# Layer 0's modulation vector as one-column f32 products of TensorE, with a new order of the first steps

### What is the reference?

```python
cs = jax.nn.silu(c)                                    # (8, 1024)
for l in range(2):
    mod = (cs @ ada_w[l] + ada_b[l])[:, None, :]       # ada_w[l]: (1024, 6144) f32
    sh1, sc1, g1, sh2, sc2, g2 = jnp.split(mod, 6, axis=-1)
    h = rmsnorm(x, norm1_g[l]) * (1.0 + sc1) + sh1     # x: (8, 2048, 1024) f32
    p = h @ w_in[l]
    y = ...                                            # three mixers: RG-LRU, HGRN2, RWKV-7
    x = x + g1 * (y @ w_out[l])
    h = rmsnorm(x, norm2_g[l]) * (1.0 + sc2) + sh2
    x = x + g2 * swiglu(h, ffn_w_gate[l], ffn_w_up[l], ffn_w_down[l])
```

### Which lines change?

- The host stores layer 0's `ada_w` tiles turned: in group `j` the partition is now the input index within a block of 128, and each of the 8 blocks of 128 columns is one stationary operand.
- `c` comes as 128 x 8 (`CC`, 4 KB) in place of a 128 x 1024 broadcast (`CB`, 512 KB), and silu is taken of that. The broadcast is still loaded for layer 1.
- TensorE computes each of the 48 groups as 8 accumulated f32 products of 128 x 128 by 128 x 1 into column `j` of PSUM bank 7. VectorE's 48 products of 128 x 1024 with their sums are gone; it adds the bias from PSUM, in three parts as before.
- In the start TensorE runs 10 groups, the first block's norm product, and then 6 groups. A tile is reloaded when TensorE, no longer VectorE, is done with it.
- The tick lists of steps 0 to 2 are in another order. One wait is added on VectorE in steps 1 to 3.

```diff
 START_0 = (
-    "ci*5 ab ci*2 ab*3 ci*3 ab ci*7 norm*2 ab b2 cp ab b2*2 cp*2 ab b2*2 cp ab*3 cp ab a2*2 ab a2 b2*2 ab b2*3 a2 "
+    "ab ci*6 ab ci*4 ab ci*2 ab ci ab ci*3 norm*2 ci ab cp ab b2*3 cp b2*2 ab cp ab cp ab*2 cp a2 ab a2 ab b2*2 "
...
 START_1 = (
-    "ada scan ci scan ab ci ab scan ab ada scan*2 ci scan*2 ab ci ab*2 ada scan*2 ab scan ab ci ab ci ada scan ci "
+    "scan ada ci ab scan*2 ci scan ab scan ci ada scan ada ab*2 ci ada ab scan ab scan ci scan ab scan*2 ada ci "
...
 START_2 = (
-    "ab ada*2 ci*2 scan ada scan*4 ab ci ab ada ab*3 ada ci ab scan ci scan*2 ada scan ab scan*3 ada ab scan*2 "
+    "ada*4 ci ab ci ab scan*4 ci ab*2 ada ab scan*2 ab ci*2 ab ada ci scan*2 ab scan ab*2 scan*4 b2 ada b2 ci ada "
...
+    def ada_group(pe, j):
+        pe.wait_ge(*ada_sig(j).of(j))
+        for k in range(8):
+            last = pe.matmul(pb(7)[:, j:j + 1], AW[j % NAB][:, k * 128:k * 128 + 128], CC[:, k:k + 1], start=k == 0, stop=k == 7)
+        last.then_inc(*ada_pe.up("g", j))
...
     def tensor_program(eng):
         pe = HeldPe(eng)
         pe.wait_ge(*consts.of("pool"))
-        for _ in pe_norm(pe, 0):
-            pass
+        pe.wait_ge(*ada_act.of("c"))
+        for j in range(16):
+            ada_group(pe, j)
+            if j == 9:
+                for _ in pe_norm(pe, 0):
+                    pass
...
     def act_start(act):
-        act.wait_ge(*ld_crow.of())
-        act.activation(CB, CB, AF.Silu).then_inc(*ada_act.up("c"))
+        act.wait_ge(*ld_ccol.of())
+        act.activation(CC[:], CC[:], AF.Silu).then_inc(*ada_act.up("c"))
...
-        for j in range(16):
-            ada_group(dve, j)
-            if j in (3, 6, 9, 12):
-                next(norm)
+        for _ in range(4):
+            next(norm)
+        ada_part(dve, 15)
...
-    def ada_group(dve, j):
-        dve.wait_ge(*ada_sig(j).of(j))
-        w = AW[j % NAB]
-        dve.scalar_tensor_tensor(w, w, 1.0, CB, ALU.mult, ALU.mult, accum_out=MODR[0][:, j:j + 1]).then_inc(*ada_dve.up("g", j))
+    def ada_part(dve, j):
         if j in ADA_PARTS:
-            dve.wait_ge(*ada_dve.of("g", j))
-            ada_ready(dve, 0, j, 0)
+            dve.wait_ge(*ada_pe.of("g", j))
+            ada_ready(dve, 0, j, pb(7))
...
     def load_ada(eng, n):
         if n >= NAB:
-            eng.wait_ge(*ada_dve.of("g", n - NAB))
+            eng.wait_ge(*ada_pe.of("g", n - NAB))
...
+        if 1 <= s <= 3:
+            dve.wait_ge(*a_dve.of("y", s - 1))
```

More of the change, by code:

```diff
@@ L210 @@
 START_0 = (
-    "ci*5 ab ci*2 ab*3 ci*3 ab ci*7 norm*2 ab b2 cp ab b2*2 cp*2 ab b2*2 cp ab*3 cp ab a2*2 ab a2 b2*2 ab b2*3 a2 "
-    "b2*2 norm b2*3 cp b2 a2 b2 norm a2 b2*3 norm b2 a2 b2*3 norm*4 b2*2 norm b2*2 a2 norm a2*2 ")
+    "ab ci*6 ab ci*4 ab ci*2 ab ci ab ci*3 norm*2 ci ab cp ab b2*3 cp b2*2 ab cp ab cp ab*2 cp a2 ab a2 ab b2*2 "
+    "ab b2*2 a2 b2 a2 b2 cp b2*2 a2 b2 norm b2 a2 b2*3 norm a2 b2 norm b2 norm*2 b2*2 norm b2*2 norm*2 b2*3 a2 "
+    "norm a2*2 b2 ")
 START_1 = (
[4 rows of a table removed]
-    "norm out b2*2 a2 norm ada b2 a2 norm*2 b2 norm b2 norm out b2 out norm out ada b2 norm b2 ada out*3 b2 out "
-    "b2 norm a2*2 out ada out b2 a2 b2*2 ")
-START_2 = (
[5 rows of a table removed]
[6 rows of a table added]
+START_2 = (
[5 rows of a table added]
 STEP_ORDER = (
@@ L388, in emit @@
     crow_d = din("crow", [128, D])
+    ccol_d = din("ccol", [128, 8])
     ident_d = din("ident", [128, 64])
@@ L441, in emit @@
     EPS = tile("EPS", [128, 6])
+    CC = tile("CC", [128, 8])
     IDB = tile("IDB", [128, 64], BF16)
@@ L456, in emit @@
     XB = cut(FFN, HM * TF // 2, 3 * 8 * TB, "p (b f t) -> p b f t", b=3, f=8)
-    CB = FFN[:, 0:D]
     AW = [FFN[:, D * (i + 1):D * (i + 2)] for i in range(NAB)]
@@ L549, in by256 @@
         return ap.rearrange("p (a b) -> p a b", b=TB)
-    ld_cols, ld_cst, ld_crow = sig("ld_cols", 16), sig("ld_cst", 16), sig("ld_crow", 16)
+    ld_cols, ld_cst, ld_ccol = sig("ld_cols", 16), sig("ld_cst", 16), sig("ld_ccol", 16)
     ld_small, ld_gup = sig("ld_small", 16), sig("ld_gup", 16)
@@ L561, in emit @@
     consts, idbf, lay_act, lay_dve = sig("consts"), sig("idbf"), sig("layer_consts_act"), sig("layer_consts_dve")
-    ada_act, ada_dve, state0 = sig("ada_act"), sig("ada_dve"), sig("state_zeroed")
+    ada_act, ada_pe, ada_dve, state0 = sig("ada_act"), sig("ada_pe"), sig("ada_dve"), sig("state_zeroed")
     ld_fac, ld_x14, st_last = sig("ld_fac", 16), sig("ld_x14", 16), sig("st_last", 16)
@@ L1032, in pe_run, with pe_ada @@
         make = {"ab": pe_ab, "ci": pe_ci, "scan": pe_scan, "gu": pe_gu, "dh": pe_dh, "a2": pe_a2, "b2": pe_b2,
-                "cp": pe_cp, "out": pe_out, "norm": pe_norm, "gs": pe_gs, "ds": pe_ds}
+                "cp": pe_cp, "out": pe_out, "norm": pe_norm, "ada": pe_ada, "gs": pe_gs, "ds": pe_ds}
         weave(s, {n: make[n](pe, *a) if n in make else iter(range(ticks_of(n, a))) for n, a in plan(s).items()})
+    def ada_group(pe, j):
[3 more added lines that the diff above has]
+        last.then_inc(*ada_pe.up("g", j))
+    def pe_ada(pe, s):
+        n = 16 + sum(k for at_, k in ADA_GROUPS.items() if at_ < s)
+        for i in range(ADA_GROUPS[s]):
+            ada_group(pe, n + i)
+            yield
     def tensor_program(eng):
@@ L1519, in dve_start @@
             dve.tensor_scalar(DER[l][:, 0:2], DER[l][:, 0:2], -4.0, None, ALU.mult).then_inc(*lay_dve.up("nsp4", l))
-        dve.wait_ge(*ada_act.of("c"))
         norm = dve_norm(dve, 0)
-        for j in range(16):
-            ada_group(dve, j)
-            if j in (3, 6, 9, 12):
-                next(norm)
+        for _ in range(4):
+            next(norm)
+        ada_part(dve, 15)
         for _ in norm:
             pass
-    def ada_group(dve, j):
-        dve.wait_ge(*ada_sig(j).of(j))
-        w = AW[j % NAB]
-        dve.scalar_tensor_tensor(w, w, 1.0, CB, ALU.mult, ALU.mult, accum_out=MODR[0][:, j:j + 1]).then_inc(*ada_dve.up("g", j))
+    def ada_part(dve, j):
         if j in ADA_PARTS:
-            dve.wait_ge(*ada_dve.of("g", j))
-            ada_ready(dve, 0, j, 0)
+            dve.wait_ge(*ada_pe.of("g", j))
+            ada_ready(dve, 0, j, pb(7))
     def ada_half(dve, j, d):
@@ L1546, in ada_half, with ada_ready @@
             dve.wait_ge(*ada_dve.of("sum", j))
-            ada_ready(dve, 1, j, 1)
-    def ada_ready(dve, l, j, r):
+            ada_ready(dve, 1, j, MODR[1])
+    def ada_ready(dve, l, j, raw):
         a, b, o = ADA_PARTS[j]
-        dve.tensor_tensor(MOD[l][:, a:b], MODR[r][:, a:b], col(f"ada_b{l}", a, b - a), ALU.add).then_inc(*ada_dve.up("mod", l, a))
+        dve.tensor_tensor(MOD[l][:, a:b], raw[:, a:b], col(f"ada_b{l}", a, b - a), ALU.add).then_inc(*ada_dve.up("mod", l, a))
         if o is not None:
@@ L1559, in dve_ada @@
         for i in range(ADA_GROUPS[s]):
-            ada_group(dve, n + i)
+            ada_part(dve, n + i)
             yield
@@ L2141, in x_traffic @@
                 sp.dma_start(out=xf_part(q, k), in_=xpart(mid_d[q // (NQ // L)], q, k)).then_inc(*ld_xf.up(q, k))
-        sp.dma_start(out=CB, in_=crow_d).then_inc(*ld_crow.up())
+        sp.dma_start(out=CC[:], in_=ccol_d).then_inc(*ld_ccol.up())
         sp.dma_start(out=COLS[:], in_=cols_d).then_inc(*ld_cols.up())
@@ L2242, in make_in_maps @@
     f = lambda a: np.ascontiguousarray(np.asarray(a, np.float32))
-    ada = np.asarray(inp["ada_w"], np.float32).transpose(0, 2, 1).reshape(L, 48, 128, D)
+    ada = np.asarray(inp["ada_w"], np.float32).transpose(0, 2, 1).reshape(L, 48, 128, D).copy()
+    ada[0] = np.asarray(inp["ada_w"], np.float32)[0].reshape(8, 128, 48, 128).transpose(2, 1, 0, 3).reshape(48, 128, D)
     shared = {
@@ L2256, in make_in_maps @@
         m["crow"] = np.ascontiguousarray(np.broadcast_to(c[b], (128, D)))
+        m["ccol"] = np.ascontiguousarray(c[b].reshape(8, 128).T)
         maps.append(m)
```

### What does the profiler show before the change?

The page is one execution under the profiler, slowest core; times in us unless marked ns, Lnnn a source line. Parts: engine busy times, 40 slices in busy tenths (PEclk is TensorE's granted clock), DMA queues, the critical chain, the costliest instruction groups (busy, mean ns, idle before and its releaser), DMA issues.

```text
span 2346.8 us, 60381 instructions; the slowest of 8 cores (2313.1 to 2346.8 us)
## 1 busy us (share of the span) xinstructions
PE 2064.0 (88%) x23994; PEld 1320.9 (56%) x23994; DVE 1642.4 (70%) x3467; ACT 1276.7 (54%) x2698; POOL 100.8 (4%) x213
## 2 busy tenths in 40 slices
PE   0567575999999999999989999999999999999987
PEld 0455354656465555656555655656565655656666
DVE  4376868677796968677785958677786959675353
ACT  2454445565664746566655747565665647463231
POOL 1101011000000000000000000000000000000000
PEclk9777787999999999999999999999999999999999
DMA  9965999989789796969788786968447644645677
GB/s 246 241 180 135 264 182 166 217 195 241 217 209 284 196 249 196 248 180 259 213 219 244 175 226 147 251 175 253 119 153 220 199 145 130 202 160 162 203 222 258
DMA packets 213496, 480.09 MB, mean 205 GB/s; under 512 B 25840, under 2 KB 27632, under 8 KB 205296
## 3 DMA queue, kind: packets, MB, share of 16 engines
q1 hardware_dynamic: 198656, 407.00, 58.7%
q0 software_dynamic: 10384, 52.97, 15.2%
q10 hardware_dynamic: 4176, 16.25, 2.3%
HBM read 494.73 MB, written 78.12 MB: 244 GB/s over the span
## 4 chain that ended last, share of the span: by engine, by line
PE 54%; DVE 15%; ACT 14%; DMA 13%; issue 2%; SPq 2%; ACTq 0%; DVEq 0%; POOLq 0%
PE PS L111 54%; DMA wbf<-wbf 8%; ACT L83 4%; DVE FFN L94 3%; ACT E L83 2%; ACT RX L83 2%; DMA FFN<-xT 2%; DVE NST L94 1%; DVE RX L91 1%; ACT SG L83 1%; DMA FFN<-ada_w 1%; DVE NSQ L91 1%; SPq L2184 1%; ACT SQ L83 1%; DVE wbf L94 1%
## 5 line engine op out<-in xcount | busy, mean ns | idle before, releaser
L111 PE MATMUL PS<-H,wbf 128*128 128x512 bf16 (+1 forms) x3168 | 682.2, 360 | 51.2 <-ACT SG L83 33.7
L111 PE MATMUL PS<-HBF,wbf 128*128 128x256 bf16 x3456 | 430.4, 281 | 44.5 <-DMA wbf<-wbf 18.4
L111 PEld LDWEIGHTS PS<-H,wbf 128*128 128x128 bf16 x3168 | 283.6, 98 | 303.5 <-issue 58.7
L111 PEld LDWEIGHTS PS<-HBF,wbf 128*128 128x128 bf16 x3456 | 333.2, 100 | 112.7 <-issue 29.9
L111 PE MATMUL PS<-FFN,wbf 128*128 128x512 bf16 x1232 | 287.3, 379 | 0.0
L111 PEld LDWEIGHTS PS<-RX 64*64 64x64 bf16 x6144 | 127.5, 111 | 121.7 <-issue 66.6
L103 DVE CAST RX<-PS 128x384 bf16<-128x384 f32 (+1 forms) x160 | 82.7, 517 | 155.0 <-PE PS L111 155.0
L86 ACT CAST RX<-PS 128x384 bf16<-128x384 f32 (+1 forms) x160 | 71.5, 447 | 219.2 <-PE PS L111 219.2
L111 PE MATMUL PS<-RX 64*64 64x64 bf16 (+1 forms) x6144 | 161.7, 195 | 33.0 <-DVE RX L91 22.5
L111 PEld LDWEIGHTS PS<-FFN,wbf 128*128 128x128 bf16 x1232 | 117.0, 98 | 122.6 <-DVE FFN L94 1.4
L94 DVE SCALAR_TENSOR_TENSOR FFN<-PS,MOD,FFN 128x256 f32<-128x256 f32 (+1 forms) x248 | 140.0, 596 | 37.5 <-PE PS L111 33.2
(11 more groups left out here) (226 smaller groups left out, 3536.2 us busy)
## 6 DMA issues: line engine op xcount, KB each, us to landing
wbf<-wbf SPq DMA_DIRECT2D x1154, 256.0 KB, 6.8
wbf<-wts POOLq DMA_DIRECT2D x202, 256.0 KB, 8.6
wbf<-ada_w SPq DMA_DIRECT2D x96, 256.0 KB, 7.2
FFN<-ada_w ACTq DMA_DIRECT2D x27, 512.0 KB, 8.1
FFN<-ada_w SPq DMA_DIRECT2D x21, 512.0 KB, 13.0
xmid<-FFN SPq DMA_DIRECT2D x8, 1024.0 KB, 8.5
xend<-FFN SPq DMA_DIRECT2D x16, 512.0 KB, 13.0
XN<-xend SPq DMA_DIRECT2D x8, 1024.0 KB, 10.9
```

The costliest lines, as they stand in the source:

```text
L111: return self.on(self.eng.matmul(*a, **k))
```

### What were the times without the change?

| | us |
|---|---|
| time of the kernel, median of 3 runs (range) | 2342.55 (2340.5 to 2349.19) |
| the profiled execution's own time | 2348.41 |
| its span on the slowest core (core 5) | 2346.8 |
| TensorE busy (matmuls) | 2064.0, 88% |
| TensorE weight loads, beside the matmuls | 1320.9, 56% |
| VectorE busy | 1642.4, 70% |
| ScalarE busy | 1276.7, 54% |
| chain of work that ended last: TensorE / VectorE / ScalarE / DMA | 54% / 15% / 14% / 13% |

### Faster or slower?

The edit cost 1.8% of the run time.

The kernel after is slower: 1.0181 times the kernel before, 95% interval 1.0149 to 1.0213, which on 2342.55 us is 42 us. The median of its five runs is 2400.64 us; two of them are disturbed and left out of the comparison, and the other three are 2387.87, 2389.3 and 2400.64 us. The profiled execution took 2389.3 us, its slowest core 2387.8 us against 2346.8 us before.

The account below looks back on a forecast made before the run. Transfers were taken to set the pace ahead of step 0; in steps 1 and 2 no engine was full, VectorE nearest. 2342.5 - 3 (start) - 15 (VectorE) + 8 (TensorE) - 2 (clock, order) is about 2330 us, range 2306 to 2350.

Parts of the forecast that it names:

- The start: Ahead of step 0: one 512 KB load goes, first product waits for 4 KB, TensorE just keeps up; 3 us gained.
- The price of a group: On TensorE: eight f32 weight loads of 254 to 328 ns, with product 0.3 us each, 2.4 us a group.
- The charge of 8 us for TensorE's time on the chain: Steps 1 and 2: 32 groups, about 77 us, mostly fit TensorE's roughly 105 us idle of 300; 8 us lost.
- its strongest way to the other side: Steps 1 and 2: weight loads ahead of scan products cost 30 us, giving 2355 us; slower by over 0.5% had 0.17.
- A busier TensorE may hold the upper clock level longer: TensorE's clock stays high longer; together with the order's earlier start for transfers of 250 to 300 us, 2 us gained.
- VectorE's relief: Steps 1 and 2: VectorE loses 32 products, 38.5 us, of which an estimated 15 us lie on the chain; 15 us gained.
- The new order: Transfers of 250 to 300 us start earlier; together with TensorE's upper clock level held longer, 2 us gained.

### Why was the prediction wrong?

The forecast was 2330 us (2306 to 2350), slightly faster; the kernel became slower by 1.8% (about 42 us). The main cause: in steps 1 and 2 the one-column f32 products keep TensorE busy for 85.44 us from 150 to 400 us, in a program order where the scan stands behind them, and at a low clock: 0.59 in the mean of 200 to 300 us, against 0.74 before. With seven of the eight products of each of these groups left out the kernel took 1.0004 times the time before. A higher clock gives back about half of the loss: with 128 equal columns in each product, same weight loads, the ratio was 1.0100 (1.0077 to 1.0123) against 1.0198 (1.0175 to 1.0221) with one, on the same chip. On the six cores that then had 0.86 to 0.88, the first feed-forward product of step 3 came 34 us earlier than on the same cores with one column (446.7 against 481.0 us in the median), where the whole loss at that point is some 43 us (437.6 us before).

**The start, forecast 3 us faster: near in size by luck, wrong in its picture.** The prediction said that TensorE just keeps up with the tiles, at 2.4 us a group against the 2.1 us in which one arrives. It took 3.43 us a group, so that the 16 groups ended at 67.9 us, where VectorE's last product had ended at 53.0 us. Still the norm product of block 1 came 2.95 us earlier (139.70 against 142.65 us on the slowest cores, 1.3 us in the medians of the eight). In the chain of waits of both kernels a projection of step 0 is released by a weight transfer, at 100.57 us before and 97.48 us after, so the late groups were not what step 0 waited for last. But the gain belongs to the new order and not to the products: with the new order and VectorE's products that transfer's release came at 93.29 us and the norm product at 135.1 us in the median, earlier than in either kernel. On the chip of that run a kernel with the start of the kernel after had it at 136.9 us, so against VectorE's products those of TensorE lost about 2 us there.

**The price of a group, forecast 2.4 us: mis-sized.** The estimate took the 254 to 328 ns of an f32 weight load as the price of one product. But an f32 product leaves two weight load records and two matmul records, and their spans overlap, so the distance from one product to the next, and not the span of one record, is the price. Measured, a product takes 0.24 us at 2.4 GHz (1.95 us a group) and 0.43 us at 1.2 GHz (3.43 us). The total for steps 1 and 2, 77 us forecast and 85.44 measured, was off by less, as both levels occur. The Trainium skill, FP8 and Floating Point Precision, TensorE Precision Notes, says that true FP32 takes four passes, and TensorE: Matmul & The Clock Gate, LDWEIGHTS, gives a load as columns / 1.2 in ns: 107 ns for 128 columns, by which my estimate is 4 x 107 = 427 ns a product. The trace agrees at the lower level (429 ns: 34.30 us for 80 products). At the upper level it shows 244 ns, 61 ns a pass, and there the measurement decides.

**The charge of 8 us for TensorE's time on the chain: the step that failed.** The prediction set the 77 us against 105 us of idle time and let most of it vanish there. Idle time inside a scan is time between dependent steps; filling it with blocks of 2 to 3.5 us lengthens the steps. At 230.65 us in the kernel after, for one, a group of 3.17 us stands between two products of the scan. TensorE went to 88.09 busy us of 100 between 200 and 300 us, and pieces of it up to 19.52 us long stand unbroken in the chain, where the longest before was 5.90 us. Leaving out seven eighths of the products of steps 1 and 2 brought the ratio from 1.0181 (1.0198 when repeated) to 1.0004, 41 to 45 us: this is the price, at the clock they ran at, of what was charged at 8. The prediction named this as its strongest way to the other side, at 30 us and a time of 2355 us; the mechanism was that one, the size larger.

**"A busier TensorE may hold the upper clock level longer": wrong in direction.** TensorE got busier and its clock fell, from 0.74 to 0.59 between 200 and 300 us and from 0.78 to 0.73 between 150 and 400 us. Part of the first fall came with the new order: with it and VectorE's products the clock was 0.62 to 0.68 from 200 to 300 us, and 0.74 to 0.77 from 150 to 400 us. In the start it worked from 12.27 to 67.9 us without a pause and its groups kept the pace of 1.2 GHz; with 128 columns on the same weights they were at 2.05 us each from 25.64 us on. What the trace calls busy, weight loads for a single column, didn't raise the clock. The Trainium skill, TensorE: Matmul & The Clock Gate, What's actually happening, says that "the default state is throttled, and activity releases the throttle". The trace agrees where TensorE streams more: in the start of this kernel the pace stayed at that of 1.2 GHz, though the trace shows it busy, and in the start with 128 columns the groups reached the pace of 2.4 GHz. With 1, 64 and 128 columns the mean clock from 200 to 300 us on the slowest core of each was 0.59 (0.61 when repeated), 0.73 and 0.72, and with 128 columns 0.86 to 0.88 on six of eight cores. A low clock alone was not the cost either: with seven eighths of the products left out it was 0.65 and the time was as before the change. It costs most where TensorE is nearly full.

**VectorE's relief, forecast 15 us: not measured by itself.** The new order with VectorE's products took 1.0042 (1.0017 to 1.0066); with VectorE relieved and one eighth of TensorE's products in their place, 1.0004 (0.9972 to 1.0036). So the relief, net of the products in the start and of the 12.64 us of TensorE that were left in steps 1 and 2, is worth about 9 us, with intervals that overlap; 15 us is not excluded. It could not pay for the products: VectorE went from 82.42 to 46.51 busy us of 100 and the kernel became slower.

**The new order, forecast as part of 2 us gained:** with VectorE's products and the added wait the kernel took 1.0042 (1.0017 to 1.0066), about 10 us more, though it was ahead at the norm product of block 1; which of the two costs it was not separated. Whether it helps the kernel after isn't known: with the old order that took 1.0213 (1.0181 to 1.0244), against 1.0181 and 1.0198 with the new.

What stays open: how the 41 to 45 us divide exactly between the time of the products at the upper level and the clock, since the 128-column groups take a little longer (2.05 us at the upper level against 1.95) and two cores of that run had a granted clock of 0.81 for long stretches (2.31 to 2.42 us a group); why those two had it; and why the new order alone lowers the clock.

### What carries over to other kernels?

A matrix-vector product in f32 is nearly all weight load: price it per pass of the weights, at both clock levels, and count the records of an f32 product before taking one as the whole. Before moving work from the busiest engine, ask of the other not how much idle time it has but how long its idle pieces are, and whether its order lets the moved blocks slip behind the dependent work. TensorE's busy share doesn't say that it will be at 2.4 GHz: read the granted clock of the stretch, and where no record covers it, the time of one group; here the same weights with the column repeated ran at a higher clock.

### What did the runs show of the hardware that I had not expected?

- With f32 weight loads of one column each, TensorE ran for 55 us at the pace of 1.2 GHz without a pause (16 groups of 3.43 us and one short norm product). With 64 columns the start was the same (3.44 us); with 128 the groups fell to 2.05 us.
- Streaming 128 columns in place of one takes hardly longer on the same f32 weights (2.05 us a group against 1.95 at 2.4 GHz), and doing 128 times the arithmetic made the kernel 23 us faster (2354.87 against 2377.71 us).
- The granted clock was not always one of the two levels: two cores of one die had 0.81 from 155 to 200 us in the run with 128 columns, and a group took 2.42 us there against 2.05 us at 1.00.
- The granted clock of a stretch ahead of the first clock record is shown as 1.00; here the durations told that it was 0.50.
